# Four buffers for the normalised rows, stores issued ahead of the last weight loads, first selection straight from the ranks

**Profiler page.** One profiled execution on the slowest core, in us unless ns is written; L12 is line 12 of the kernel. 1 busy time (PEld: TensorE's weight loads), 2 busy tenths in 40 slices (PEclk: granted clock), 3 DMA queues, 4 the chain that ended last, 5 costly groups with the idle time before them and its releaser, 6 DMA issues.

```text
span 2368.3 us, 44246 instructions
## 1 busy us (share of the span) xinstructions
PE 2110.1 (89%) x16968; PEld 1018.9 (43%) x16968; DVE 811.9 (34%) x1839; ACT 265.1 (11%) x576; POOL 139.1 (6%) x203
## 2 busy tenths in 40 slices
PE   4998898889879999995899999999999999999980
PEld 3455554556454444444244444434434434434330
DVE  0277756775683100024122212212212212212215
ACT  2111121111112100001010001000001001001000
POOL 0001111111020000000000000000000000000003
PEclk8899999999989999995899999999999999999995
DMA  9173322332133222153699999999999999999984
GB/s 291 37 229 107 107 68 93 105 106 77 47 98 107 71 80 80 44 204 142 257 361 382 382 388 395 378 383 393 375 382 392 375 383 393 377 385 390 379 313 177
DMA packets 236812, 576.25 MB, mean 243 GB/s; under 512 B 20615, under 2 KB 152743, under 8 KB 201959
## 3 DMA queue, kind: packets, MB, share of 16 engines
q1 hardware_dynamic: 214688, 540.70, 63.0%
q0 software_dynamic: 6112, 21.76, 2.9%
q10 hardware_dynamic: 15975, 13.30, 1.7%
HBM read 550.17 MB, written 25.51 MB: 243 GB/s over the span
## 4 chain that ended last, share of the span: by engine, by line
PE 50%; SPq 25%; issue 8%; DVE 7%; DMA 7%; POOL 1%; ACT 1%; DVEq 0%; ACTq 0%; POOLq 0%
PE ps L1343 30%; SPq L441 13%; PE ps L1623 9%; PE ps L1644 6%; DMA ring<-in_w_gate_up_dram 5%; SPq L437 5%; SPq L446 3%; SPq L451 2%; DVE c L975 2%; PE ps L1450 1%; DMA hT<-h_rows,tok 1%; SPq L308 1%; DMA h_rows<-yT 1%; POOL ring L598 1%; PE ps L1610 1%
## 5 line engine op out<-in xcount | busy, mean ns | idle before, releaser
L1623 PE MATMUL ps<-ring,hT 128*32 128x512 f32 x6336 | 701.4, 596 | 39.3 <-DMA ring<-in_w_gate_up_dram 38.3
L1343 PE MATMUL ps<-hT,ring 128*128 128x512 f32 x1024 | 465.3, 614 | 36.4 <-DVE ring L1105 36.4
L1623 PEld LDWEIGHTS ps<-ring,hT 128*32 128x32 f32 x6336 | 197.5, 110 | 491.1 <-issue 395.7
L1644 PE MATMUL ps<-ring,seg 128*32 128x256 f32 x6336 | 350.0, 381 | 3.6 <-ACT seg L842 3.6
L1343 PEld LDWEIGHTS ps<-hT,ring 128*128 128x128 f32 x1024 | 200.9, 198 | 284.6 <-issue 284.2
L1644 PEld LDWEIGHTS ps<-ring,seg 128*32 128x32 f32 x6336 | 202.6, 110 | 139.0 <-ACT seg L842 3.8
L1265 DVE TENSOR_TENSOR hT<-ps,bgu 128x512 f32<-128x512 f32 x99 | 68.0, 687 | 374.0 <-PE ps L1623 374.0
L975 DVE SCALAR_TENSOR_TENSOR c<-ring,pcur,c 128x512 f32<-128x512 f32 x232 | 155.5, 742 | 0.0
L825 ACT ACTIVATE mm<-hT 128x256 f32<-128x256 f32 x99 | 44.9, 453 | 762.6 <-DVE hT L1267 762.6
L1257 DVE CAST tok<-ps 96x1 int32<-96x1 f32 x34 | 5.2, 154 | 339.9 <-PE ps L1343 339.9
L1343 PE MATMUL ps<-ring,hT 128*128 128x256 f32 x512 | 111.8, 379 | 0.0
(11 more groups left out here) (232 smaller groups left out, 1409.2 us busy)
## 6 DMA issues: line engine op xcount, KB each, us to landing
ring<-in_w_gate_up_dram SPq DMA_DIRECT2D x264, 1024.0 KB, 19.8
ring<-in_w_down_dram SPq DMA_DIRECT2D x264, 512.0 KB, 19.7
ring<-in_w_ada_dram SPq DMA_DIRECT2D x24, 1024.0 KB, 8.6
ring<-in_w_in_dram SPq DMA_DIRECT2D x48, 512.0 KB, 4.7
ring<-in_w_in_dram SPq DMA_DIRECT2D x16, 1024.0 KB, 5.4
item_rows<-zs ACTq DMA_DIRECT2D x132, 96.0 KB
bgu<-in_b_gate_up_dram SPq DMA_DIRECT2D x132, 64.0 KB
ring<-decay_rows SPq DMA_DIRECT2D x8, 1024.0 KB, 7.0
```

Source lines behind the costliest of these rows:

```text
L1343: last = T.matmul(out_, lhs(k), rhs(k), start=(k == 0), stop=(k == n - 1))
L1623: last = T.matmul(ps[j * GT:(j + 1) * GT, g, :], xT[:, k, g * GT:(g + 1) * GT], gu[:, k, j * GUW:(j + 1) * GUW], start=(k == 0), stop=(k = ...
L1644: last = T.matmul(ps[j * GT:(j + 1) * GT, 3 + g // 2, (g % 2) * DW:(g % 2 + 1) * DW], hidT[:, k % 2, g, k // 2, :], dn[:, k, j * DW:(j + 1 ...
```

**Timings so far.**

| what | value |
|---|---|
| median of 3 runs | 2373.99 us (2371.21 to 2378.14) |
| profiled execution, its own time | 2370.08 us |
| span of the profile | 2368.3 us |
| mean granted TensorE clock | 0.945 of full speed |
| PE busy | 2110.1 us (89%) |
| DVE busy | 811.9 us (34%) |
| memory traffic | 576.25 MB, mean 243 GB/s |

**Computes.**

```python
x = x + gate1 * (merged @ w_o)
h = modulate(rms_norm(x, norm2_w), shift2, scale2)        # 512 x 1024, the "normalised rows"
logits = h @ w_router + b_router
top_vals, top_idx = lax.top_k(logits, 4)
top_w = softmax(top_vals)
for e in range(32):                                       # w_gate_up[e] 1024x2048, w_down[e] 1024x1024
    xb = h[tokens of e]
    hid = clamped_swiglu(xb @ w_gate_up[e] + b_gate_up[e])
    y[tokens of e] += w * (hid @ w_down[e] + b_down[e])
x = rms_norm(x + gate2 * y)
```

**Patch.** The rows `h2` get four buffers, one for each tile, in `hT`, which no longer holds anything in use. SP issues all four stores and only then the last weight blocks of the first expert. PE counts the ranks of a tile from the masks as they come and signals them before the total counts. The selection of the first item (expert 0, whose slots are its ranks below 96) is made from the ranks directly, ahead of the tables; the slot of each token's choice and the softmax weights move behind the selection of the second item. The waits for the tables, with the loads of the item counts into registers, move back on every engine: on POOL behind the first gather, on PE behind the first item's matmuls, on SP behind the refill for the second item.

```diff
-        h2 = yT[:, 8:12, :]...rearrange("p (t d) -> p t d", t=2)
+        h2 = hT[:, :, :]...rearrange("p (t d) -> p t d", t=TT)
@@ SP
             for t in range(TT):
                 sp.wait_ge(h2_ok, 2 * (t + 1))
-                sp.dma_start(h_rows[ch(t), :], h2[:, t % 2, :]).then_inc(hrow_out[t % 2], 16)
-                if t == 0:
-                    sp.wait_ge(o_pe, 2 * TT)
-                    for k in range(6, KT):
-                        load_gu(0, k)
-                    for k in range(KT):
-                        load_dn(0, k)
+                sp.dma_start(h_rows[ch(t), :], h2[:, t, :]).then_inc(hrow_out, 16)
+            sp.wait_ge(o_pe, 2 * TT)
+            for k in range(6, KT):
+                load_gu(0, k)
+            for k in range(KT):
+                load_dn(0, k)
...
-            refill_gu(1)
+            refill_gu(1, 1)
+            sp.wait_ge(tab_ok, 5)
@@ POOL
-            pool.wait_ge(tab_ok, 5)
-            items = pool.value_load(...)
...
-            for s in range(2):
-                pool.wait_ge(hrow_out[s], 32)
+            pool.wait_ge(hrow_out, 16 * TT)
             pool.wait_ge(side_out, 16 * SIDE)
             gather(0, first=True)
+            pool.wait_ge(tab_ok, 5)
+            items = pool.value_load(...)
@@ DVE
             def second_norm(t):
                 dve.wait_ge(rstd_ok, t + 2)
-                if t >= 2:
-                    dve.wait_ge(hrow_out[t % 2], 16)
-                    dve.wait_ge(h2T_pe, t - 1)
...
-            dve.wait_ge(exw_ok, TT)
-            link(V.reciprocal(esum[:, :], esum[:, :]))
-            for t in range(TT):
-                link(V.tensor_scalar(tw[:, t, :], ew[:, t, :], esum[:, t:t + 1], None, ALU.mult))
             dve.wait_ge(rank_pe, 1)
             dve.wait_ge(mask_ok, TT)
+            ranks = ps[:, 3, 0:TT * NE].rearrange("p (t n) -> p t n", t=TT)
+            link(V.scalar_tensor_tensor(rel[:, :], ranks[:, :, 0], 1.0, mask[:, :, 0], ALU.add, ALU.mult))
+            V.tensor_scalar(rel[:, :], rel[:, :], -1.0, None, ALU.add).then_inc(sel_ok, 1)
+            dve.wait_ge(sel_ok, 1)
+            for t in range(TT):
+                V.tensor_scalar(sel[:, t, :], io96[:, :], rel[:, t:t + 1], None, ALU.is_equal).then_inc(sel_ok, 1)
+            dve.wait_ge(tok_pe, 1)
+            V.tensor_copy(tok[0:SLOTS, :], ps[0:SLOTS, 7, 500:501]).then_inc(tok_ok, 1)
+            dve.wait_ge(rank_pe, 2)
             ... (the slot tables)
-            select(0, 0, first=True)
             select(1, 1)
+            ... (slotk, slotki; reciprocal of esum, tw: moved here)
+            dve.wait_ge(tab_ok, 4)
+            items, final = ...
             swiglu(0, first=True)
@@ PE
-            for t in range(TT + 1):
-                o = ps[:, 2, t * NE:(t + 1) * NE]
-                pe.wait_ge(mask_ok, min(t + 1, TT))
-                for j in range(min(t, TT)):
-                    last = T.matmul(o, ones[:, :], mask[:, j, :], ...)
-                if t < TT:
-                    T.matmul(o, before[:, :], mask[:, t, :], ...)
+            for t in range(TT):
+                for j in range(t):
+                    if t == 3 or j == t - 1:
+                        pe.wait_ge(mask_ok, j + 1)
+                    T.matmul(rank(t), ones[:, :], mask[:, j, :], start=(j == 0), stop=False)
+                if t == TT - 1:
+                    for j in range(t):
+                        T.matmul(ps[:, 4, 0:NE], ones[:, :], mask[:, j, :], start=(j == 0), stop=False)
+                pe.wait_ge(mask_ok, t + 1)
+                last = T.matmul(rank(t), before[:, :], mask[:, t, :], start=(t == 0), stop=True)
             last.then_inc(rank_pe, 1)
-            pe.wait_ge(tab_ok, 5)
-            items, final = ...
+            T.matmul(ps[:, 4, 0:NE], ones[:, :], mask[:, TT - 1, :], start=False, stop=True).then_inc(rank_pe, 1)
...
             hidden(0)
+            pe.wait_ge(tab_ok, 5)
+            items, final = ...
             item(1, first=True)
```

More of the change, by code:

```diff
@@ L144, in build @@
         x2 = yT[:, 0:8, :].rearrange("p a b -> p (a b)").rearrange("p (t d) -> p t d", t=TT)
-        h2 = yT[:, 8:12, :].rearrange("p a b -> p (a b)").rearrange("p (t d) -> p t d", t=2)
+        h2 = hT[:, :, :].rearrange("p a b -> p (a b)").rearrange("p (t d) -> p t d", t=TT)
         h2T = yT[:, 12:16, :].rearrange("p a b -> p (a b)").rearrange("p (t k n) -> p t k n", t=2, k=KT)
@@ L273, in build @@
         ada_in = [sem(f"ada_in{i}") for i in range(2)]
-        hrow_out = [sem(f"hrow_out{i}") for i in range(2)]
+        hrow_out = sem("hrow_out")
         gu_in = [sem(f"gu_in{k}") for k in range(KT)]
@@ L461, in _, with refill_gu @@
                 sp.wait_ge(h2_ok, 2 * (t + 1))
-                sp.dma_start(h_rows[ch(t), :], h2[:, t % 2, :]).then_inc(hrow_out[t % 2], 16)
-                if t == 0:
-                    sp.wait_ge(o_pe, 2 * TT)
-                    for k in range(6, KT):
-                        load_gu(0, k)
-                    for k in range(KT):
-                        load_dn(0, k)
+                sp.dma_start(h_rows[ch(t), :], h2[:, t, :]).then_inc(hrow_out, 16)
[4 more added lines that the diff above has]
+                load_dn(0, k)
             sp.wait_ge(x2_ok, 4 * TT)
             sp.dma_start(fn, final_norm_w.partition_broadcast(P)).then_inc(fn_in, 16)
[L472 to L478, removed]
+            def refill_gu(i, e):
                 for k in range(KT):
@@ L491, in refill_dn @@
                 load_bdn(e)
-            refill_gu(1)
+            refill_gu(1, 1)
+            sp.wait_ge(tab_ok, 5)
+            final = sp.value_load(ntot[0:1, 1:2], min_val=NE - 1, max_val=MAXI - 1)
+            before_final = sp.value_load(ntot[0:1, 2:3], min_val=NE - 2, max_val=MAXI - 2)
             with sp.Fori(1, final) as i:
-                refill_gu(i + 1)
+                refill_gu(i + 1, sp.value_load(eid[0:1, bass.ds(i + 1, 1)], min_val=0, max_val=NE - 1))
                 refill_dn(i, i - 1)
@@ L572, in _ @@
                 rstd_of(t, 1, D, EPS, sq_ok, TT + t + 1, rms_ok, t + 2, rstd_ok)
-            pool.wait_ge(tab_ok, 5)
-            items = pool.value_load(ntot[0:1, 0:1], min_val=NE, max_val=MAXI)
             def gather(i, first=False):
@@ L583, in gather @@
                     bass.IndirectOffsetOnAxis(ap=tok[0:SLOTS, :].bitcast(U32), axis=0)).then_inc(xg_in, 16)
-            for s in range(2):
-                pool.wait_ge(hrow_out[s], 32)
+            pool.wait_ge(hrow_out, 16 * TT)
             pool.wait_ge(side_out, 16 * SIDE)
             gather(0, first=True)
+            pool.wait_ge(tab_ok, 5)
+            items = pool.value_load(ntot[0:1, 0:1], min_val=NE, max_val=MAXI)
             with pool.Fori(1, items + 1) as i:
@@ L810, in _ @@
                                      accum_out=esum[:, t:t + 1]).then_inc(exw_ok, 1)
-            act.wait_ge(tab_ok, 5)
-            items = act.value_load(ntot[0:1, 0:1], min_val=NE, max_val=MAXI)
-            final = act.value_load(ntot[0:1, 1:2], min_val=NE - 1, max_val=MAXI - 1)
             def rows_out(i):
@@ L848, in _ @@
             hidden_in(0, first=True)
+            act.wait_ge(tab_ok, 5)
+            items = act.value_load(ntot[0:1, 0:1], min_val=NE, max_val=MAXI)
+            final = act.value_load(ntot[0:1, 1:2], min_val=NE - 1, max_val=MAXI - 1)
             with act.Fori(1, items) as i:
@@ L1159, in second_norm @@
                 dve.wait_ge(rstd_ok, t + 2)
-                if t >= 2:
-                    dve.wait_ge(hrow_out[t % 2], 16)
-                    dve.wait_ge(h2T_pe, t - 1)
-                V.scalar_tensor_tensor(h2[:, t % 2, :], x2[:, t, :], rstd[:, t:t + 1], a2row, ALU.mult, ALU.mult).then_inc(h2_ok, 1)
+                V.scalar_tensor_tensor(h2[:, t, :], x2[:, t, :], rstd[:, t:t + 1], a2row, ALU.mult, ALU.mult).then_inc(h2_ok, 1)
                 dve.wait_ge(h2_ok, 2 * t + 1)
-                V.tensor_tensor(h2[:, t % 2, :], h2[:, t % 2, :], s2row, ALU.add).then_inc(h2_ok, 1)
+                V.tensor_tensor(h2[:, t, :], h2[:, t, :], s2row, ALU.add).then_inc(h2_ok, 1)
             for t in range(TT):
@@ L1200, in _ @@
                 V.tensor_reduce(mask[:, t, :], oh[:, t].rearrange("p k e -> p e k"), AX.X, ALU.add).then_inc(mask_ok, 1)
-            dve.wait_ge(exw_ok, TT)
-            link(V.reciprocal(esum[:, :], esum[:, :]))
-            for t in range(TT):
-                link(V.tensor_scalar(tw[:, t, :], ew[:, t, :], esum[:, t:t + 1], None, ALU.mult))
             dve.wait_ge(rank_pe, 1)
             dve.wait_ge(mask_ok, TT)
+            ranks = ps[:, 3, 0:TT * NE].rearrange("p (t n) -> p t n", t=TT)
[7 more added lines that the diff above has]
+            dve.wait_ge(rank_pe, 2)
             f = "p t n -> p (t n)"
-            link(V.tensor_copy(pos.rearrange(f), ps[:, 2, 0:TT * NE]))
-            link(V.tensor_copy(cnt, ps[:, 2, TT * NE:(TT + 1) * NE]))
+            link(V.tensor_copy(pos.rearrange(f), ps[:, 3, 0:TT * NE]))
+            link(V.tensor_copy(cnt, ps[:, 4, 0:NE]))
```

(39 more changed lines are left out.)

**Effect.** Change in run time: -0.95%.

| | before | after |
|---|---|---|
| median | 2373.99 us (5 runs, 2371.21 to 2378.14) | 2354.55 us (5 runs, 2344.51 to 2356.97) |
| ratio | | 0.9905, 95% interval 0.9879 to 0.9931 |
| profiled execution | 2370.08 us | 2354.55 us |
| span of the profile | 2368.3 us | 2352.8 us |
| granted TensorE clock | 0.945 | 0.948 |

The kernel became 19.4 us faster by the medians; 2353 us were predicted, 2345 to 2360 as the range. The ratio is that of the means (2374.1 and 2351.5 us, a difference of 22.6), and its interval leaves room for 16 to 29 us. The two profiled executions alone differ by 15.5 us.

What follows compares the result with a forecast made beforehand. One chain of waits through every engine, from output projection to first expert item, was taken as the bound; 4.8 + 3.1 + 13.1 - 1 = 20 us gave 2354 us. Predicted: 2353 us, range 2345 to 2360.

Steps and rivals of the forecast that it cites:

- the store wait: Ahead of the fourth tile of rows: its transposes can start at 1089.3 us instead of 1094.12, 4.8 us saved.
- the ranks: From the last mask to the tables' first operation: an estimated 0.6 us instead of 3.7, so 3.1 us go.
- the tables: From 1107.44 us to the end of the four selections: about 1.4 us remain of 14.5, so 13.1 go.
- moved register loads: On PE, where the loads now stand between two items: about 1 us back.
- the way to a slower end: Expert stage: second gather late behind moved tables, PE loses its lead, longer gathers eat the gain, ending near 2382 us.
- The passing on to the end: Expert stage: time saved before the first item should pass to the end, PE and DMA engines both being full.

**Why the prediction was right, and which term was mis-sized.**

The change made the kernel 19.4 us faster (2373.99 to 2354.55 us, ratio 0.9905, interval 0.9879 to 0.9931). The main cause is that the chain from the last output product to the first expert item's matmuls went from 62.3 to 43.0 us, 19.3 us, and that most of this, 13.3 us, is the slot tables, with the register loads behind them, that DVE no longer goes through ahead of the first selection. The prediction, 2353 us, had the mechanism. Of the terms that it added up to 20 us (4.8 for the store wait, 3.1 for the ranks, 13.1 for the tables, less 1 for moved register loads) one was too large by 2.4 us and the three others were too cautious by 1.6 together, so it is partly luck that the sum, 2354 us, came out so close (the 2353 then named is one lower, with no term for it). That 19.3 us of chain and 19.4 us of time agree is partly luck too: the two profiled executions differ by 15.5 us only, as the last output product came 1.8 us later in the changed kernel, its first item took 1.3 us longer and the rest of the expert stage 0.7 us.

**The store wait: 4.8 us predicted, 5.3 measured.** Before, the fourth tile of normalised rows waited 18 us for a store that stood behind 6 MB of weights. The prediction said that only 4.8 us of that would count, as PE needs about 6.7 us a tile for transposes, copies and router product at half its clock (1081 to 1097.68 us of the trace after: a granted clock of 0.50) and would itself come to the fourth tile only 4.8 us earlier. The last mask came at 28.9 us after the last output product instead of 34.2. With the four buffers and the new order of the stores alone, the first item started 7.0 us earlier (1.5 of them because the clock fell later in that run), and the time moved by 2.9 us by the medians (2375.41 to 2372.50 us, ratio 0.996, interval 0.9928 to 0.9993, which is 2 to 17 us). Who reads 17 us off the longest wait of the chain would have been wrong by ten. Of the two things in this part the buffers are enough: with four buffers and the stores left behind the weights the kernel took 2350.43 us, no worse than the whole change, and the selection was no later. Whether the new order alone would be enough was not tried. An estimate from the trace of the changed kernel says that it would. There the second tile's store left at 1061.47 us, and no store issued from then on took over 4.5 us to land. With two buffers the fourth tile would then wait only for PE's transposes of the second, which end at 1079.77, and would be normalised 2.5 us later, 8 us before PE takes it up at 1090.93.

The Trainium skill, in DMA: Bandwidth & Descriptors, section Queues, rings and completion order, says that one issuer's row has a ring on each DMA engine whose descriptors are consumed in order. The traces agree: 512 KB of rows issued behind the weight blocks took 16.85 us to land, and 2.9 us (median of the last three stores) in the changed kernel, with the weight blocks behind them:

```profile
h_rows<-hT SPq DMA_DIRECT2D x3, 512.0 KB, 2.9
```

**The ranks: 3.1 us predicted, 0.7 measured.** This is the mis-sized term. The step was that with one product left behind the last mask, the ranks would cost some 0.6 us instead of 3.7. It overlooked where the products stand in the order of PE's program: all rank products, those of the first three tiles as well, stand behind the last router product. The first mask was there at 1080.83 us, and still PE began with the rank products at 1097.68; at half clock (0.50) they took 5.6 us in one unbroken row, to 1103.24. The last mask needs only 2.5 us from the same moment, so the selection waited 3.05 us for PE. This is shown by moving the three products for the total counts (1.28 us) behind the signal: the wait fell by 1.28 us to 1.77, and the first item started 1.2 us earlier. With the selection's change alone, where the masks came as late as before, the products still stood behind the last router product and the wait was 2.8 us.

**The tables: 13.1 us predicted, 13.3 measured.** From the first operation on the ranks to the end of the four selections were 14.5 us, and are now 1.2. With this half of the change alone, and the store wait of 18 us left standing, the first item started 14.6 us earlier and the kernel took 2358.18 us (ratio 0.994, 0.9908 to 0.9972). The two halves give 7.0 and 14.6 us, 21.6 together, and 20.1 without the 1.5 us of the clock, against 19.3 for both: they add up, with less than a microsecond of overlap.

**Moved work behind the first item: 1 us back predicted for register loads, 0.1 measured.** PE stood 0.10 us between the first item's last transposes and the second item. The tables themselves ran beside the first item's matmuls. The second gather, which now waits for the tables, left 18.7 us after the first item's start instead of 13.9, and kept PE waiting for 0.46 us, in a gap in which PE waits for DVE in any case: from the end of the first item's gate-up matmuls to its hidden transposes were 6.0 us in both. So the way to a slower end that the prediction named, a late second gather by which PE loses its lead, did not come about. What was given back instead, 1.3 us over the first item (30.9 to 32.2 us), is mostly the first 96 matmuls, 13.28 us instead of 12.16, at a clock that had yet to come back up (0.79 over these matmuls against 0.86). In the four experiments the same matmuls took 11.80 to 13.11 us, and 13.09 where only the buffers and the stores had changed, so this does not hang on the moved tables.

**The passing on to the end** is borne out, but not to a microsecond: from the second item's start to the end of the span were 1205.6 us before and 1206.3 after. That these two lie so close is chance, as the same stretch took from 1194.0 to 1216.9 us in the experiments. The prediction's reason, that PE and the DMA engines are both full there, fits what the stretches show (PE busy 119.97 of 120 us, DMA share 1.02).

**What to carry to other kernels.**

Before a wait of the chain is written down as a gain, ask what each engine would reach next without it: here an 18 us wait hid PE's own pace and was worth 5. Work placed later in an engine's program than its data allows is paid behind whatever stands ahead of it (here 5.6 us), so products on early masks belong between the router tiles, where PE idles for the copies, and not behind them (that version was not tried). A pipeline's first item deserves its own short way to its data: the general tables can be made while it runs.

**What the runs showed of the hardware.**

The expert stage moves the same bytes in every run, yet its length differs by more than the change is worth: from the second item's start to the end of the span it took 1194.0 us in the run with the counts moved and 1216.9 in the profiled run with the selection alone. Waits of PE, first of the selection alone, then of the counts moved (line, waited for, us in total, times, longest):

```profile
PE ps L1627 <- DMA ring<-in_w_gate_up_dram: 45.7, 41, 2.2
```

```profile
PE ps L1622 <- DMA ring<-in_w_gate_up_dram: 27.2, 35, 1.6
```

And a stretch of 300 us at the same distance from the first item, in the same order (the last three numbers of such a line are the granted clock, the DMA share and GB/s):

```profile
1822.33:2122.33 300.00, 281.95 (x3328) 115.55 (x3324) 63.40 (x185) 24.04 (x56) 8.23 (x9) 1.00 1.02 380
```

```profile
1814.86:2114.86 300.00, 287.24 (x3460) 120.41 (x3456) 68.88 (x199) 26.05 (x61) 7.30 (x8) 1.00 1.02 386
```

At a DMA share of 1.02 in both, the weights came at 380 and at 386 GB/s, and the 18.5 us by which the waits for weights differ are most of the 22.9 us. What sets the rate of a run stays open; no experiment was made on it. It is why a few microseconds at the front are read from a trace here and not from times.

The other surprise is that TensorE's clock falls at different points of the same work. PE is idle for 2.8 us ahead of the first router product, and the stretch of this product had a granted clock of 0.61 in the kernel after, mostly the lower of the two levels (1.2 and 2.4 GHz), and it took 3.08 us. With the rows alone it took 1.97 us, and the stretch of it and the transposes right behind it had 0.95. The two stretches, in this order:

```profile
1074.92:1077.81 2.89, 2.88 (x16) 2.89 (x17) 2.15 (x3) 0.00 (x0) 0.84 (x2) 0.61 0.47 177
```

```profile
1076.38:1079.00 2.62, 2.62 (x22) 2.62 (x23) 1.87 (x3) 0.00 (x0) 0.84 (x2) 0.95 0.50 194
```

A chain that leads through PE moved by 1.5 us with it. The product took 3.07 or 3.08 us before, in the whole change and with the counts moved, and 1.97 us in the three other experiments. The rise back to the higher level moves as well: the first item's first 96 matmuls, the same work in all six traces, took from 11.80 us at a mean clock of 0.89 to 13.28 us at 0.79. The Trainium skill, in TensorE: Matmul & The Clock Gate, section What's actually happening, says that the point at which the clock rises varies from run to run; the traces agree, with these 11.80 to 13.28 us. That the fall moves too is what the times of the first router product show.
